# Splitting the modulation weights of the later quarters into fp32r halves for TensorE

## The diff under test

The SH chunks of quarters 1 to 3 are split: ScalarE rounds a chunk into `start_hi` (two slots), GpSimd subtracts and leaves the rest, in place, in `start_lo`. TensorE multiplies both halves by a four-column table: the two columns of `cond` rounded, and their rests. Its four result rows are turned and added in two steps. ScalarE splits in three groups a pass (units 1, 3 and 5). The ring of the SC chunks goes from four slots to two.

```diff
         def sums_slot(n):
-            return first_x[:, 6 + n % 4, :, :] if n % 4 < 2 else first_c[:, 4 + n % 4, :, :]
+            return first_x[:, 6 + n % 2, :, :]
...
-                sp.wait_ge(start_step, 32 if n < 4 else 32 + 4 * (n - 3))
-                sp.dma_start(sums_slot(n), ada_rows(q, SC1 * P + g * ADA_COLS)).then_inc(sums_full[n % 4], 16)
+                sp.wait_ge(start_step, 32 if n < 2 else 32 + 4 * (n - 1))
+                sp.dma_start(sums_slot(n), ada_rows(q, SC1 * P + g * ADA_COLS)).then_inc(sums_full[n % 2], 16)
...
+            def split_lo(n):
+
+                pool.wait_ge(start_hi_made, n + 1)
+                nc.gpsimd.tensor_tensor(start_lo[:, n % 4, :, :], start_ring[:, n % 4, :, :], start_hi[:, n % 2, :, :], ALU.subtract
+                                        ).then_inc(start_lo_made, 1)
+
             pool.wait_ge(first_used, 8)
-            for j in range(ADA_WIDE[0]):
+            for g in range(3):
                 for q in range(8):
...
+                    if g < ADA_WIDE[0] and q < 2:
+                        early_chunk(g, q)
+                    split_lo(8 * g + q)
+                    if g < ADA_WIDE[0] and q >= 2:
+                        early_chunk(g, q)
...
+            def split_hi(n):
+
+                se.wait_ge(start_full[n % 4], 16 * (n // 4 + 1))
+
+                wait(se, start_used, n - 1)
+                nc.scalar.activation(start_hi[:, n % 2, :, :], start_ring[:, n % 4, :, :], ACT.Copy).then_inc(start_hi_made, 1)
...
+            nc.scalar.activation(cond_r[:, :, 0:2], cond[:, :, :].rearrange("p c k -> p k c"), ACT.Copy).then_inc(cond_split, 1)
+
+            split_at = {1: (0, 1, 2), 3: (3, 4, 5), 5: (6, 7)}
             for g in range(4):
                 for u in range(8):
                     n = 8 * g + u
                     if n + 2 < V_UNITS:
                         hi((n + 2) // 4, (n + 2) % 4)
                     if n == 1:
+                        split_hi(0)
+                        split_hi(1)
                         keep_tokens(1, xn_c, ctx_kept)
                         modulate(0, 1)
+                        split_hi(2)
                     if 2 <= n < 10:
                         keep_v(n - 2)
+                    if g < 3 and n != 1:
+                        for q in split_at.get(u, ()):
+                            split_hi(8 * g + q)
...
+            ve.wait_ge(cond_split, 1)
+            nc.vector.tensor_tensor(cond_r[:, :, 2:4], cond[:, :, :].rearrange("p c k -> p k c"), cond_r[:, :, 0:2], ALU.subtract).then_inc(cond_split, 1)
...
-                pe.wait_ge(start_full[n % 4], 16 * (n // 4 + 1))
-                multiply(n % 8, start_ring[:, n % 4, :, :]).then_inc(start_used, 1)
+                if n == 0:
+                    pe.wait_ge(cond_split, 2)
+                pe.wait_ge(start_lo_made, n + 1)
+                for t in range(2):
+                    k = 2 * (n % 8) + t
+                    mm(ps[0:4, 6, :], cond_r[:, k, 0:4], start_hi[:, n % 2, t, :], start=(k == 0), stop=False)
+                    last = mm(ps[0:4, 6, :], cond_r[:, k, 0:4], start_lo[:, n % 4, t, :], start=False, stop=(k == 15))
+                last.then_inc(start_used, 1)
```

More of the change, by code:

```diff
@@ L190, in program @@
         start_ring = at("start_ring", [P, 4, 2, ADA_COLS], F32, at_u + 48 * KB)
+        start_lo = at("start_lo", [P, 4, 2, ADA_COLS], F32R, at_u + 48 * KB)
+        start_hi = at("start_hi", [P, 2, 2, ADA_COLS], F32R, at_u + 88 * KB)
+        cond_r = at("cond_r", [P, KT, 4], F32R, at_ada + 6 * KB)
         first_x = at("first_x", [P, 8, 2, ADA_COLS], F32, at_x)
@@ L195, in program @@
         broad_sum = at("broad_sum", [P, D], F32, at_u + 80 * KB)
-        mod_rows = at("mod_rows", [2, ADA_COLS], F32, at_ada + 4 * KB)
+        mod_rows = at("mod_rows", [4, ADA_COLS], F32, at_ada + 4 * KB)
         start_sum = at("start_sum", [P, 2, ADA_COLS], F32, at_ada)
@@ L278, in program @@
         start_used = sem("start_used")
-        sums_full = [sem(f"sums_full{n}") for n in range(4)]
+        start_hi_made, start_lo_made, cond_split = sem("start_hi_made"), sem("start_lo_made"), sem("cond_split")
+        sums_full = [sem(f"sums_full{n}") for n in range(2)]
         start_step, start_reduced = sem("start_step"), sem("start_reduced")
@@ L492, in ada_slab, with early_chunk @@
                                    ).then_inc(ada_full[q % slots], 16)
+            def early_chunk(j, q):
+                wait(pool, ada_step, 16 * j + 2 * q - 2)
+                pool.dma_start(early_ring[:, q % 2, :, :],
+                               ada_w[0][:, 2 * q:2 * q + 2, (ADA_FIRST + j) * ADA_COLS:(ADA_FIRST + j + 1) * ADA_COLS]
+                               ).then_inc(early_full[q % 2], 16)
+            def split_lo(n):
+                pool.wait_ge(start_hi_made, n + 1)
+                nc.gpsimd.tensor_tensor(start_lo[:, n % 4, :, :], start_ring[:, n % 4, :, :], start_hi[:, n % 2, :, :], ALU.subtract
+                                        ).then_inc(start_lo_made, 1)
             pool.wait_ge(first_used, 8)
-            for j in range(ADA_WIDE[0]):
+            for g in range(3):
                 for q in range(8):
[L498 to L501, removed]
+                    if g < ADA_WIDE[0] and q < 2:
[3 more added lines that the diff above has]
+                        early_chunk(g, q)
             wide_slab = lambda j: ada_slab(j, 0, j * ADA_COLS + ADA_FIRST * ADA_COLS, ADA_SLOTS_KV)
@@ L585, in copy_rows @@
                 wait(se, mod_turned, g)
-                nc.scalar.activation(mod_rows[:, :], ps[0:2, 6, :], ACT.Copy).then_inc(mod_copied, 1)
+                n = 2 if g == 0 else 4
+                nc.scalar.activation(mod_rows[0:n, :], ps[0:n, 6, :], ACT.Copy).then_inc(mod_copied, 1)
+            def split_hi(n):
+                se.wait_ge(start_full[n % 4], 16 * (n // 4 + 1))
+                wait(se, start_used, n - 1)
+                nc.scalar.activation(start_hi[:, n % 2, :, :], start_ring[:, n % 4, :, :], ACT.Copy).then_inc(start_hi_made, 1)
             def modulate(g, m):
-                se.wait_ge(mod_made, 2 * g + 2)
+                se.wait_ge(mod_made, 3 * g + 2)
                 xn, dst, table = ((xn_l, xs, vec), (xn_c, cs, ctx_mod))[m]
@@ L1090, in start_chunk @@
                 else:
-                    ve.wait_ge(sums_full[n % 4], 16 * (n // 4 + 1))
+                    ve.wait_ge(sums_full[n % 2], 16 * (n // 2 + 1))
                     rows = sums_slot(n)
@@ L1116, in add_mods @@
                 add_mod(SC1 + 4 * g, ps[:, 7, 0:8].rearrange("p (c k) -> p c k", c=2))
-                add_mod(SH1 + 4 * g, ps[:, 7, 8:16].rearrange("p (k c) -> p c k", c=2))
+                if g == 0:
+                    add_mod(SH1, ps[:, 7, 8:16].rearrange("p (k c) -> p c k", c=2))
+                for h in range(2 if g > 0 else 0):
+                    if h == 1:
+                        ve.wait_ge(mod_made, 3 * g + 1)
+                    add_mod(SH1 + 4 * g, ps[:, 7, 8:24].rearrange("p (k h c) -> p h c k", h=2, c=2)[:, h, :, :])
             ve.wait_ge(cond_made, 1)
@@ L1742, in multiply_next @@
                     pe.wait_ge(mod_copied, n // 8 + 1)
-                pe.wait_ge(start_full[n % 4], 16 * (n // 4 + 1))
-                multiply(n % 8, start_ring[:, n % 4, :, :]).then_inc(start_used, 1)
+                if n == 0:
[6 more added lines that the diff above has]
+                last.then_inc(start_used, 1)
             def make_mods(g):
                 pe.wait_ge(mod_copied, g + 1)
-                wait(pe, mod_made, 2 * g)
+                wait(pe, mod_made, 3 * g - 1)
+                n = 2 if g == 0 else 4
                 for t in range(4):
-                    last = nc.tensor.transpose(ps[:, 7, 8 + 2 * t:10 + 2 * t], mod_rows[:, P * t:P * t + P], ident[0:2, 0:2])
+                    last = nc.tensor.transpose(ps[:, 7, 8 + n * t:8 + n * t + n], mod_rows[0:n, P * t:P * t + P], ident[0:n, 0:n])
                 last.then_inc(mod_turned, 1)
```

## The computation

```python
def adaln(cond, w_ada, b_ada):
    mod = jax.nn.silu(cond) @ w_ada + b_ada
    return jnp.split(mod, N_MOD, axis=-1)

def modulate(h, shift, scale):
    return h * (1.0 + scale) + shift
...
    sh1, sc1, g1, sh2, sc2, g2 = [m[:, None, :] for m in adaln(c, w_ada[i], b_ada[i])]
    hl = modulate(rmsnorm(xl), sh1, sc1)
    csh1, csc1, cg1, csh2, csc2, cg2 = adaln(c_ctx, w_ada[i], b_ada[i])
    hc = modulate(rmsnorm(xc), csh1, csc1)
...
    vl = yl[..., 2 * QK_WIDTH:]   # yl = hl @ w_qkv
    vc = kv_c[..., QK_WIDTH:]     # kv_c = hc @ w_qkv[:, QK_WIDTH:]
```

## The kernel as it stood

| | |
|---|---|
| time, median of 3 | 2642.47 us (2641.66 to 2648.39) |
| the profiled execution | 2646.22 us, span 2644.5 us |
| TensorE busy | 2585.2 us (98%) |
| VectorE busy | 2048.2 us (77%) |
| ScalarE busy | 1287.5 us (49%) |
| GpSimd busy | 197.9 us (7%) |
| chain that ended last | PE 86%, DVE 7%, ACT 3% |
| SH chunks of the later quarters on TensorE (L1730, `start_ring`) | 96 records of 592 ns, from 51.0 to 234.2 us |

### Profiler output for the unedited kernel

One profiled execution on the slowest core, in us unless ns is written; L12 is line 12 of the kernel. 1 busy time (PEld: TensorE's weight loads), 2 busy tenths in 40 slices (PEclk: granted clock), 3 DMA queues, 4 the chain that ended last, 5 costly groups with the idle time before them and its releaser, 6 DMA issues.

```text
span 2644.5 us, 39817 instructions
## 1 busy us (share of the span) xinstructions
PE 2585.2 (98%) x14346; PEld 2185.0 (83%) x14346; DVE 2048.2 (77%) x2709; ACT 1287.5 (49%) x1729; POOL 197.9 (7%) x301
## 2 busy tenths in 40 slices
PE   7999999998999999999999999999999999999998
PEld 3666788876888888888888888888888888888887
DVE  6776988676788888997888799979888876765443
ACT  5322233467655555555444454445555555554443
POOL 2000222000000000110111001101000000000000
PEclk9999999998999999999999999999999999999998
DMA  9764988334567877987899779968688866665553
GB/s 364 257 229 165 301 279 281 115 104 134 184 198 260 260 259 234 292 280 221 285 290 291 251 261 333 332 239 277 214 267 269 270 185 191 190 190 183 186 181 125
DMA packets 464927, 623.53 MB, mean 236 GB/s; under 512 B 18773, under 2 KB 404215, under 8 KB 457617
## 3 DMA queue, kind: packets, MB, share of 16 engines
q1 hardware_dynamic: 424256, 450.94, 51.8%
q0 software_dynamic: 40208, 170.51, 20.0%
q10 hardware_dynamic: 320, 0.13, 0.0%
HBM read 619.41 MB, written 2.10 MB: 235 GB/s over the span
## 4 chain that ended last, share of the span: by engine, by line
PE 86%; DVE 7%; ACT 3%; issue 2%; DMA 1%; SPq 0%; ACTq 0%; POOL 0%; DVEq 0%
PE ps L1885 46%; PE ps L1887 23%; PE ps L1875 4%; PE ps L1876 2%; PE ps L1730 2%; PE ps L1788 2%; PE ps L1790 2%; PE ps L1789 2%; DVE w_lo L1109 1%; ACT w_hi L605 1%; DVE s_max L1445 1%; ACT rot L660 1%; DMA first_x<-in_w_ada_dram 0%; DVE xm L1335 0%; DMA raw<-in_sconv_w_in_dram 0%
## 5 line engine op out<-in xcount | busy, mean ns | idle before, releaser
L605 ACT ACTIVATE w_hi<-raw 128x1024 fp32r<-128x1024 f32 (+1 forms) x800 | 830.2, 1040 | 800.7 <-PE ps L1887 495.6
L1109 DVE TENSOR_TENSOR w_lo<-raw,w_hi 128x1024 fp32r<-128x1024 f32 (+1 forms) x800 | 955.7, 1200 | 329.1 <-ACT w_hi L605 326.8
L1885 PE MATMUL ps<-xs,w_hi 128*128 128x512 f32 x2944 | 1038.7, 398 | 3.4 <-DVE w_lo L1109 3.3
L1887 PE MATMUL ps<-xs,w_lo 128*128 128x256 f32 x2944 | 822.2, 279 | 0.0
L1885 PEld LDWEIGHTS ps<-xs,w_hi 128*128 128x128 f32 x2944 | 552.3, 188 | 136.5 <-issue 7.1
L1887 PEld LDWEIGHTS ps<-xs,w_lo 128*128 128x128 f32 x2944 | 555.0, 189 | 3.3 <-issue 3.1
L1885 PE MATMUL ps<-act,w_hi 128*128 128x512 f32 x1408 | 497.6, 398 | 0.0
L1887 PE MATMUL ps<-act,w_lo 128*128 128x256 f32 x1408 | 394.5, 280 | 0.0
L1885 PEld LDWEIGHTS ps<-act,w_hi 128*128 128x128 f32 x1408 | 264.5, 188 | 64.5
L1887 PEld LDWEIGHTS ps<-act,w_lo 128*128 128x128 f32 x1408 | 265.7, 189 | 0.0
L1885 PE MATMUL ps<-xs_sin,w_hi 128*128 128x512 f32 x704 | 249.5, 399 | 2.7 <-DVE w_lo L1109 2.6
(11 more groups left out here) (253 smaller groups left out, 3220.7 us busy)
## 6 DMA issues: line engine op xcount, KB each, us to landing
raw<-in_ffn_w_up_dram SPq DMA_DIRECT2D x352, 512.0 KB, 4.6
ada_ring<-in_w_ada_dram POOLq DMA_DIRECT2D x168, 512.0 KB, 5.4
raw<-in_ffn_w_down_dram SPq DMA_DIRECT2D x128, 512.0 KB, 3.8
raw<-in_attn_w_qkv_dram SPq DMA_DIRECT2D x96, 512.0 KB, 5.0
broad_ring<-in_w_ada_dram POOLq DMA_DIRECT2D x48, 1024.0 KB, 6.5
raw<-in_sconv_w_in_dram SPq DMA_DIRECT2D x96, 512.0 KB, 5.8
raw<-in_ffn_w_down_dram SPq DMA_DIRECT2D x64, 384.0 KB, 3.4
ada_ring_kv<-in_w_ada_dram POOLq DMA_DIRECT2D x40, 512.0 KB, 5.8
```

The lines of the kernel that those rows point to most:

```text
L605: nc.scalar.activation(w_hi[:, slot, 0:n_tiles, :], raw[:, slot, 0:n_tiles, :], ACT.Copy).then_inc(hi_made, 1)
L1109: nc.vector.tensor_tensor(w_lo[:, slot, 0:n_tiles, :], raw[:, slot, 0:n_tiles, :], w_hi[:, slot, 0:n_tiles, :], ALU.subtract).then_inc(lo_ ...
L1885: mm(ps[:, bank + m, :], w_hi[:, slot, t, cols], src[:, tile + t, :], start=(is_first and t == 0), stop=False)
L1887: last = mm(ps[:, bank + m, 0:T], w_lo[:, slot, t, cols], src[:, tile + t, 0:T], start=False, stop=(is_last and t == n_tiles - 1))
```

## Expected

TensorE was taken to bound the value passes; 0 + 13 + 5 + 2 = 20 us, less some overlap, gave about 12 us slower: 2654 us, between 2631 and 2676, with chance 0.54 for slower.

## Timing with the edit

The edit cost 0.77% of the run time.

The changed kernel takes 2664.0 us, median of 4 runs (2658.69 to 2668.26), against 2642.51 us (2641.66 to 2648.39) before: the ratio is 1.0077, with a 95% interval of 1.0059 to 1.0096. It is 21.5 us slower.

What follows compares the result with a forecast made beforehand.

Steps and rivals of the forecast that it cites:

- TensorE's share of a chunk falls from 1.89 to about 0.92 us: Value-projection passes: four products replace each shift chunk's 1.89 us on TensorE, giving back 24 us for 24 chunks.
- a subtraction takes 1.6 us or more: GpSimd's subtraction of 1024 columns, priced from a 0.20 us memset of 128 columns: 1.6 us or more.
- each subtraction holds VectorE up for 1.6 to 2.4 us: GpSimd's eight SBUF-reading subtractions a pass delay VectorE 1.6 to 2.4 us each, 13 to 19 us a pass; expected in part.
- 5 us in the first: First value pass: about 5 us longer because GpSimd's subtractions hold up VectorE's sums.
- 13 us: Second value pass, VectorE busy 45.58 of 62 us: about 13 us longer from the subtractions' hold.
- 2 us in the third: Third value pass: the hold spends its 8 us gain and costs 2 us more.
- 8 us taken off for overlap with sums from PSUM: Value passes: the 20 us sum less some overlap with sums from PSUM, leaving say 12 us slower.
- some 2 us was forecast: First value pass: the first chunk should wait some 2 us.
- 4.7 us was forecast: First pass, fourth chunk: ScalarE's queued split and GpSimd's subtraction make a wait of about 4.7 us.
- the second pass gains nothing: Second value pass: TensorE already waits 2.52 us for VectorE's early sum, so a faster TensorE only waits longer.
- a gain of 8 us was forecast without the hold: Third value pass: gains 8 us if subtractions do not hold VectorE; that other side gives 2632 us, faster having chance 0.24.
- the first pass gains about nothing without the hold: First value pass: waits of the first and fourth chunks leave a gain of about nothing, before VectorE's hold is counted.

## Afterwards

### Why the prediction was right in its sign and its mechanism, and small in its size

The main cause of the 21.5 us is that GpSimd's 24 subtractions hold up VectorE, on whose sums TensorE and the queue of the transfers wait in the value passes. VectorE's operations on two SBUF tiles grew from 745 to 956 ns (scale sums), from 748 to 1092 ns (early sums) and from 1221 to 1537 ns (low halves of the value weights). That is 37 us of the 42 us that VectorE was busy longer. With the subtraction replaced by memsets, which write the same tile and read nothing, the means were back at 744, 749 and 1220 ns and the kernel at 2643.6 us, 0.9990 of before, although the ring of scale chunks still had two slots. With memsets longer than the subtraction it took 1.0007 of before. And the subtractions added alone to the kernel before, for nobody, made it 1.0048 of itself.

- That TensorE's share of a chunk falls from 1.89 to about 0.92 us, giving back 24 us, was right for a chunk at the granted clock of 1.00: it measured 0.93 us. Over the three passes TensorE's busy time fell by only 14.2 us (192.6 to 178.4 us), for its mean granted clock was lower there, as told below. That the whole execution shows 24 us less is chance: nearly 10 us of it lie in later stages, which the change does not touch.
- That a subtraction takes 1.6 us or more, priced from the memset of 128 columns, was a loose bound: it took 2.35 us at the least and 2.74 us on average. The Trainium skill, GPSIMD Engine Reference, section "Elementwise — side-by-side cycle accounting", has 4497 ns for a float32 addition of 2048 elements; half of that, 2.25 us, is an estimate for 1024, and the shortest subtraction here is near it.
- That each subtraction holds VectorE up for 1.6 to 2.4 us, a pass of sums taking 13 to 19 us longer, was right: 42 us over 24 subtractions are 1.75 us each. VectorE's busy time grew by 16.8 us in the first pass (49.22 to 65.97 us in windows from 43 us to the pass's end), by 12.3 us in the second (50.98 to 63.30 us) and by 13.2 us in the third (42.06 to 55.30 us). The Trainium skill, SBUF — State Buffer, section "Who interferes with whom", says that a VectorE instruction with two SBUF inputs contends with a GpSimd instruction that reads SBUF, and not with one that only writes it. This case agrees on both: 956 ns with the subtraction, 744 ns with the memset; and the sum with one input in PSUM took 1212 ns, 1213 before.
- The step that failed is the size of what reaches the end: "5 us in the first" pass, "13 us" in the second, 2 us in the third, and then 8 us taken off for overlap with sums from PSUM. The three passes ran 12.4, 8.5 and 2.2 us longer (their end, VectorE's addition of the new shifts and scales, moved from 104.70, 175.71 and 240.01 us to 117.05, 196.57 and 263.05 us): 23 us together. So the overlap that was taken off did not show, and that the 20 us ahead of it lie near 23 us is in part luck: the first pass cost over twice its term and the second two thirds of its own.
- In the first pass the first chunk waited 4.47 us, where some 2 us was forecast, for the four-column table, whose rests VectorE made late because a two-column operation ahead of them took 2.99 us beside a subtraction. The fourth waited 6.71 us, where 4.7 us was forecast, because the subtraction took 3.56 us there and not 1.6 us. Behind the fourth chunk's wait TensorE was granted 0.50 of its clock (84.3 to 87.2 us), with a step of 0.43 us for 0.23. Its mean granted clock over the three passes fell from 0.97, 0.93 and 0.97 to 0.87, 0.86 and 0.91, which the forecast left out.
- That the second pass gains nothing, because TensorE already waits for the early sum there, was right: that wait went from 2.52 to 9.59 us. With the subtractions replaced by memsets that pass was 0.6 us shorter than before, and the third, for which a gain of 8 us was forecast without the hold, 6.8 us shorter.
- The forecast said nothing of the ring of scale chunks cut to two slots. With four slots and the subtractions the kernel took 1.0086 of before, so the ring is not the cause; with four slots and the memsets it took 0.9958, so the ring costs some 7 us once VectorE runs free. It shows in the first pass, which with two slots and memsets was still 7.6 us longer than before, and with four slots and memsets 0.4 us; there the forecast that the first pass gains about nothing without the hold came true. So the memsets alone give back the whole loss because that 7.6 us and the third pass's gain of 6.8 us happen to cancel.
- The two costs cannot be added. Up to the start of the keys the subtractions cost 22.4 us with two slots (285.3 against 262.9 us) and 32.2 us with four (283.3 against 251.1 us): with VectorE late, the ring only decides through which wait its lateness arrives.

What stays open: a version that makes the right low halves without GpSimd's reads was not run; the 0.9958 leaves out that part of the weights' value and shows only what the rest of the change is worth. The memsets differ from the subtraction in their operation as well as in their reads; that it is the reads fits the sum with one input in PSUM, which was not held, but no other GpSimd operation that reads SBUF was run in the changed kernel. ScalarE's place of the splits was not moved in any run.

### What to carry to other kernels

An engine that is 10% busy is not free if its work reads SBUF beside VectorE: count an elementwise operation moved to GpSimd as if most of its time were taken from VectorE (here 42 of 65.7 us), and move it only where VectorE has slack before the next point at which another engine waits for it. When the same instructions with the same shapes get a longer mean in another trace, look at what ran beside them, not at what waits for them. A long wait in a queue (147.0 us here) can vanish without any gain if it only passes on the lateness of a third engine.

### What the runs showed of the hardware that was not expected

- Tiny operations are held too: `gain_o`, 128 x 2 and with one input tile, took 2.99 us beside a subtraction and 0.16 us before; `lam_prod`, 128 x 2, 1.46 us against 0.16 us.
- It goes both ways: the subtraction took 2.35 us at the least, and up to 4.70 us among VectorE's sums, where VectorE's first operations kept their length.
- A memset of GpSimd is not free of it either, but for other operations: the two one-input products that met the memsets at the beginning of a scale sum took 1.38 and 1.25 us instead of 0.48 us, while the sums with two inputs kept their 744 ns.
